# The sample rows' first projections moved into the prompt attention's last turn, the scan's first tile projected in the sample's stage, and the sample's convolution laid on 96 partitions

## The diff under test

The sample's rows are loaded into the prompt attention's x buffer after its last tile, squared by ScalarE ahead of turn 6, turned by 8 matmuls ahead of turn 7, and projected on q, k and v inside turn 7 in two groups of 32 matmuls; the results stay in PSUM banks 1 and 2. The key cache is loaded there too. The sample's stage begins with copies from these banks; behind its own work TensorE projects tile 0 of the scan on x, B, C and dt (32 matmuls), whose rows and norm factor are loaded at the start of that stage. The scan's stage takes these results from PSUM. The sample's convolution runs on 96 partitions (8 rows by 12 blocks of 128 channels) from host-laid weights, after tile 0's taps instead of ahead of its front, and its dt steps are put between those of tile 0. In the next stage, 8 loads of 16 rows take the place of one load of the sample's x, and B and C come from the same scratch tensor.

```diff
                 keep(t + 3)
+            sp.dma_start(k_cache, io["cache_swa_k"].rearrange("b s n -> s b n")).then_inc(cache_in, 16)
+            sp.wait_ge(x_seen.sem, x_seen.last(TILES))
+            sp.dma_start(x[0:DEC, :], io["x_sample"]).then_inc(x_in.sem, 16)
             with sp.Fori(TILES - 3, TILES) as t:
...
 
-            def turn(t, u, v, first=False):
+            def own_rows():
+
+                pe.wait_ge(x_in.sem, x_in.this(TILES))
+                pe.wait_ge(own_diag_ready, 1)
+                pe.wait_ge(front_fills.free[0], front_fills.at("xT0", TILES))
+                for b in range(DB):
+                    ins = nc.tensor.matmul(psum[0][:, b * DEC:(b + 1) * DEC], x[0:DEC, b * P:(b + 1) * P], own_diag, start=True, stop=True)
+                ins.then_inc(own_turned, 1)
+
+            def own_project(bank, name, col, n):
+
+                pe.wait_ge(own_hT_ready, 1)
+                pe.wait_ge(front_fills.free[bank], front_fills.at(name, TILES))
+                for b in range(DB):
+                    for j in range(4):
+                        nc.tensor.matmul(psum[bank][32 * j:32 * j + DEC, 0:n], own_hT[:, b, :], w_qkv[:, b, col + j * n:col + (j + 1) * n],
+                                         start=(b == 0), stop=(b == DB - 1), skip_group_check=True)
+
...
@@ -427,12 +455,16 @@
                     project(2, 0, u)
                 mix(t, 1, first)
                 turn_p(t, 2, first)
+                if own:
+                    own_project(1, "xT1", 0, 256)
                 if front:
                     project(2, 1, u)
                     turn_q(u)
                 turn_back(t, 0)
                 mix(t, 2, first)
                 turn_p(t, 3, first)
+                if own:
+                    own_project(2, "p0", D, P)
                 if front:
...
             with pe.Fori(1, TILES - 2) as t:
                 turn(t, t + 1, t + 2)
             turn(TILES - 2, TILES - 1, None)
-            turn(TILES - 1, None, None)
+            own_rows()
+            turn(TILES - 1, None, None, own=True)
...
+            act.wait_ge(x_in.sem, x_in.this(TILES))
+            nc.scalar.activation(junk[0:DEC, :], x[0:DEC, :], ACT.Square, accum_out=own_ms).then_inc(own_ms_ready, 1)
             turn(TILES - 2, TILES - 1, None)
             turn(TILES - 1, None, None)
...
+            pool.wait_ge(own_ms_ready, 1)
+            nc.gpsimd.tensor_scalar(own_ms, own_ms, 1.0 / D, EPS, ALU.mult, ALU.add)
+            pool.drain()
+            nc.gpsimd.tensor_tensor(own_rstd, own_ms, half[0:DEC, :], ALU.pow).then_inc(own_rstd_ready, 1)
             for t in range(TILES - 2, TILES):
                 factor(oms, orstd, oms_ready, orstd_ready, t)
...
                     outputs(t - 1, 1)
                 softmax_top(t, 1, first)
+                if own:
+                    dve.wait_ge(own_turned, 1)
+                    nc.vector.tensor_tensor(own_hT[:], psum[0][:, 0:DB * DEC].rearrange("p (b t) -> p b t", b=DB),
+                                            gain[:, :, None].broadcast_to([P, DB, DEC]), ALU.mult).then_inc(own_hT_ready, 1)
                 totals(t, 0)
                 softmax_top(t, 2, first)
                 totals(t, 1)
...
-            turn(TILES - 1, None, None)
+            dve.wait_ge(own_rstd_ready, 1)
+            nc.vector.tensor_scalar(own_diag, ident[0:DEC, 0:DEC], own_rstd, None, ALU.mult).then_inc(own_diag_ready, 1)
...
             sp.dma_start(v_cache[:], io["cache_swa_v"].rearrange("b s n -> s b n")).then_inc(cache_in, 16)
             sp.dma_start(mask[:], io["strip_mask"]).then_inc(strips_in, 16)
             sp.dma_start(own[:].rearrange("p i b -> p (i b)"), io["strip_own"]).then_inc(strips_in, 16)
+            sp.dma_start(shared["tile_hT"][:].rearrange("p b t -> p (b t)"), io["hT"][0:P, :]).then_inc(tile_in, 16)
+            sp.dma_start(shared["tile_rstd"][:], io["rstd"][0:P, :]).then_inc(tile_in, 16)
 
             for new, old in (("s_swa_k", "cache_swa_k"), ("s_swa_v", "cache_swa_v")):
                 sp.dma_start(io[new][:, 0:WINDOW - 1, :], io[old][:, 1:WINDOW, :]).then_inc(copied, 16)
...
-            pe.wait_ge(x_in, 16)
-            pe.wait_ge(diag_ready, 1)
-            for b in range(DB):
-                ins = nc.tensor.matmul(psum[0][:, b * DEC:(b + 1) * DEC], x[:, b * P:(b + 1) * P], rstd_diag[:], start=True, stop=True)
-            ins.then_inc(x_turned, 1)
-            pe.wait_ge(hT_ready, 1)
-            project(1, w_qkv, 0, 256).then_inc(projected, 1)
-            project(2, w_qkv, D, P).then_inc(projected, 1)
-
-            pe.wait_ge(cache_in, 32)
...
+            pe.wait_ge(tile_in, 32)
+            for bank, col, n in ((2, D, BANK), (3, D + BANK, BANK), (0, D + 2 * BANK, BANK), (1, D + CONV_DIM, SSD_HEADS)):
+                for b in range(DB):
+                    nc.tensor.matmul(psum[bank][:, 0:n], shared["tile_hT"][:, b, :], w_zx[:, b, col:col + n], start=(b == 0), stop=(b == DB - 1))
+            pe.drain()
...
-            dve.wait_ge(rstd_ready, 1)
-            nc.vector.tensor_scalar(rstd_diag[:], ident[0:DEC, 0:DEC], rstd[:], None, ALU.mult).then_inc(diag_ready, 1)
-            for j in range(STRIPS):
-                nc.vector.tensor_copy(bias[strip(j, HEADS)], shared["bias_row"][:])
-                nc.vector.tensor_copy(sink[strip(j, HEADS)], shared["sink_col"][:])
-            dve.wait_ge(x_turned, 1)
-            nc.vector.tensor_tensor(hT[:], psum[0][:, 0:DB * DEC].rearrange("p (b t) -> p b t", b=DB),
-                                    gain[:, :, None].broadcast_to([P, DB, DEC]), ALU.mult).then_inc(hT_ready, 1)
-            dve.wait_ge(projected, 1)
...
-            for e in (hT_in, rstd_in, stored):
-                sp.sem_inc(e.sem, 16)
-            load(0)
+            sp.sem_inc(hT_in.sem, 32)
+            sp.sem_inc(rstd_in.sem, 32)
+            sp.sem_inc(stored.sem, 16)
             sp.dma_start(rate[:], io["a_log"].broadcast_to([P, NH])).then_inc(loaded, 16)
             sp.dma_start(dt_bias[:], io["dt_bias"].broadcast_to([P, NH])).then_inc(loaded, 16)
             sp.dma_start(skip[:], io["d_skip"].broadcast_to([P, NH])).then_inc(loaded, 16)
-            sp.dma_start(past[:], io["state_conv"]).then_inc(own_loaded, 16)
-            for k in range(CONV - 1):
-                sp.dma_start(weights[:, k, :], io["conv_w"][k:k + 1, :].broadcast_to([DEC, CONV_DIM])).then_inc(own_loaded, 16)
+            sp.dma_start(io["own_x"], own_x).then_inc(own_x_stored, 16)
+            sp.dma_start(own_past[:, 0:CONV - 1, :], io["own_past"]).then_inc(own_loaded, 16)
+            sp.dma_start(own_conv[:], io["own_conv"]).then_inc(own_loaded, 16)
             sp.dma_start(io["s_conv"][:, 0:CONV - 2, :], io["state_conv"][:, 1:CONV - 1, :]).then_inc(own_stored, 16)
             sp.dma_start(io["s_conv"][:, CONV - 2, :], own_x).then_inc(own_stored, 16)
             sp.dma_start(io["gates"], own_zx[:, 0:D]).then_inc(own_stored, 16)
-            sp.wait_ge(own_weighed, 1)
-            sp.dma_start(last_weight, io["conv_w"][CONV - 1:CONV, :].broadcast_to([DEC, CONV_DIM])).then_inc(own_last_in, 16)
-            sp.dma_start(own_bias, io["conv_b"].broadcast_to([DEC, CONV_DIM])).then_inc(own_last_in, 16)
+            sp.wait_ge(own_x_stored, 16)
+            sp.dma_start(own_past[:, CONV - 1, :], io["own_x"].rearrange("b (j c) -> (b j) c", c=P)).then_inc(own_loaded, 16)
             load(1)
             sp.wait_ge(own_dt_ready, 1)
             sp.dma_start(io["dts"], own_raw[:]).then_inc(own_stored, 16)
             sp.wait_ge(own_cv_ready, 1)
-            sp.dma_start(io["rows2"], cv_own[:, 0:D]).then_inc(own_stored, 16)
-            sp.dma_start(io["bcs"], cv_own[:, D:CONV_DIM]).then_inc(own_stored, 16)
+            sp.dma_start(io["own_cv"].rearrange("b (j c) -> (b j) c", c=P), cv_own).then_inc(own_stored, 16)
...
+            def carried(name, u):
+
+                _, full = begin(name, u)
+                pe.sem_inc(full, 1)
+
...
-                if front:
+                if front and not back:
+                    for name in ("x0", "x1", "x2", "dt"):
+                        carried(name, u)
...
+            def rates():
+
+                act.wait_ge(loaded, 48)
+                nc.scalar.activation(rate[:], rate[:], ACT.Exp).then_inc(rates_ready, 1)
+
+            def own_exp():
+                act.wait_ge(own_neg_ready, 1)
+                nc.scalar.activation(own_e[:], own_neg[:], ACT.Exp).then_inc(own_e_ready, 1)
+
+            def own_log():
+                act.wait_ge(own_u_ready, 1)
+                nc.scalar.activation(own_neg[:], own_u[:], ACT.Ln).then_inc(own_log_ready, 1)
+
+            def own_silu():
+                act.wait_ge(own_convolved, 1)
+                nc.scalar.activation(cv_own, cv_own, ACT.Silu).then_inc(own_cv_ready, 1)
...
-            act.wait_ge(loaded, 48)
-            nc.scalar.activation(rate[:], rate[:], ACT.Exp).then_inc(rates_ready, 1)
-            act.wait_ge(own_neg_ready, 1)
```

(96 more changed lines are left out.)

74 lines of the change are left out of this document (31 added, 43 removed).

## The program it belongs to

```python
def sample_layer(x, cache_k, cache_v, ssm, conv, mk, mv, lp, rel_bias):
    b, t, _ = x.shape
    h = rmsnorm(x, lp['norm_mix_w'])
    q, k, v, z, xbc, dt_raw = split_in(h @ lp['w_in'])      # 1024 | 256 | 256 | 1024 | 1536 | 16 columns
    ...
    kk = jnp.concatenate([cache_k, k.reshape(b, t, ATT_KV_HEADS, ATT_HEAD_DIM)], axis=1)
    vv = jnp.concatenate([cache_v, v.reshape(b, t, ATT_KV_HEADS, ATT_HEAD_DIM)], axis=1)
    ...
    o_att = sink_attention(qh, kk, vv, rel_bias_logits(dist, rel_bias), mask, lp['attn_sinks']).reshape(b, t, ATT_WIDTH)
    xpad = jnp.concatenate([conv, xbc], axis=1)
    xs, dt, bs, cs = ssd_inputs(causal_dwconv(xpad, lp['conv_w'], lp['conv_b']), dt_raw, lp['dt_bias'])
    A = -jnp.exp(lp['a_log'].astype(jnp.float32))
    y, new_ssm = ssd_recurrent(xs, dt, A, bs, cs, ssm)
    ...

def prompt_layer(x, mem, lp, rel_bias):
    h = rmsnorm(x, lp['norm_mix_w'])
    q, k, v, z, xbc, dt_raw = split_in(h @ lp['w_in'])
    # sliding-window attention in blocks of 128 rows, then the scan in chunks of 128 rows:
    xs, dt, bs, cs = ssd_inputs(causal_dwconv(xpad, lp['conv_w'], lp['conv_b']), dt_raw, lp['dt_bias'])
    y, ssm_state = ssd_chunked(xs, dt, A, bs, cs)
    ...
```

## Where the time went without the edit

| | |
|---|---|
| Time, median of 3 (lowest to highest) | 4105.17 us (4099.78 to 4105.4) |
| The profiled execution's own time, its span | 4112.63 us, 4110.9 us |
| Prompt attention | about 0 to 380 us |
| Sample's attention | about 380 to 428 us |
| Scan | about 428 to 761 us |
| Memory keys and values, sample's scan step | from about 761 us |
| Busy over the span | PE 75%, DVE 60%, ACT 32%, POOL 32% |
| Mean granted TensorE clock | 0.882 of full speed |

### Its profile

One profiled execution on the slowest core, in us unless ns is written; L12 is line 12 of the kernel. 1 busy time (PEld: TensorE's weight loads), 2 busy tenths in 40 slices (PEclk: granted clock), 3 DMA queues, 4 the chain that ended last, 5 costly groups with the idle time before them and its releaser, 6 DMA issues.

```text
span 4110.9 us, 50741 instructions
## 1 busy us (share of the span) xinstructions
PE 3098.2 (75%) x15987; PEld 1433.4 (35%) x15987; DVE 2457.8 (60%) x5528; ACT 1313.5 (32%) x3938; POOL 1317.7 (32%) x1194
## 2 busy tenths in 40 slices
PE   7887789776797777788787768876698666666665
PEld 3444345443353333334353323423334221122211
DVE  2444565522566888645567984546777754558874
ACT  2443233100243334223344432424223322223331
POOL 0000243000243333234343443334333333434442
PEclk9998899788898999899798889988899889788887
DMA  6111000556999999999999999999999999999997
GB/s 218 41 36 60 18 21 10 203 193 241 376 402 416 402 418 385 374 419 420 413 419 406 401 400 419 420 413 419 381 413 397 394 419 419 413 417 417 415 395 301
DMA packets 250407, 1350.96 MB, mean 329 GB/s; under 512 B 30347, under 2 KB 57812, under 8 KB 116612
## 3 DMA queue, kind: packets, MB, share of 16 engines
q0 software_dynamic: 148608, 1082.20, 64.3%
q1 hardware_dynamic: 100836, 265.79, 17.4%
q10 hardware_dynamic: 720, 0.00, 0.0%
HBM read 1314.46 MB, written 35.60 MB: 328 GB/s over the span
## 4 chain that ended last, share of the span: by engine, by line
DMA 29%; DVE 17%; PE 17%; ACT 5%; issue 4%; DVEq 3%; ACTq 1%; POOL 0%; SPq 0%; POOLq 0%
DMA ex_ring<-in_expert_uv,ex_idx 25%; DVE ex_ring L3484 9%; PE psum L2774 7%; PE psum L3027 4%; ACT ex_diag L3186 2%; PE psum L3046 2%; PE psum L2750 1%; DMA pair_p<-scratch_mixed 1%; DMA ex_chunk<-in_read_wq 1%; DVEq L3487 1%; ACT ex_weight L3181 1%; ACT ex_dots L3177 1%; DVE ex_top_at L3379 1%; ACTq L3182 1%; PE psum L3094 1%
## 5 line engine op out<-in xcount | busy, mean ns | idle before, releaser
L2691 POOL DMA_INDIRECT ex_ring<-in_expert_uv,ex_idx x1024 | 1165.1, 1138 | 1925.3 <-PE psum L2774 1686.4
L2774 PE MATMUL psum<-ex_ring,ex_diag 64*64 64x512 f32 x8192 | 1223.5, 721 | 724.8 <-ACT ex_diag L3186 705.9
L3484 DVE CUSTOM_DVE_ANT_0 ex_ring<-ex_ring,ex_x_rows 128x1024 f32<-128x1024 f32 x1024 | 1246.9, 1225 | 767.8 <-DMA ex_ring<-in_expert_uv,ex_idx 683.7
L2774 PEld LDWEIGHTS psum<-ex_ring,ex_diag 64*64 64x64 f32 x8192 | 299.7, 151 | 1400.0 <-ACT ex_diag L3186 956.6
L3177 ACT ACTIVATE ex_dots<-ex_dots 128x2 f32<-128x2 f32 x512 | 104.2, 203 | 1799.0 <-DVEq L3487 1798.1
L3186 ACT ACTIVATE ex_diag<-ex_unit,ex_weight 128x64 f32<-128x64 f32 x1024 | 300.5, 340 | 35.3
L2750 PE MATMUL psum<-ex_xT,ex_chunk 128*128 128x256 f32 (+2 forms) x1280 | 280.0, 365 | 4.9 <-DMA ex_chunk<-in_route_wq 3.6
L2750 PEld LDWEIGHTS psum<-ex_xT,ex_chunk 128*128 128x128 f32 x1280 | 214.2, 203 | 173.1 <-issue 153.0
L3181 ACT ACTIVATE ex_weight<-ex_gates,ex_dots 128x1 f32<-128x1 f32 x1024 | 246.3, 287 | 36.9 <-issue 1.7
L3027 PE MATMUL psum<-ex_chunk,pair_turned_rows 128*128 128x512 f32 (+1 forms) x512 | 241.7, 611 | 4.6 <-DMA ex_chunk<-in_w_out 4.6
L1202 PE MATMUL psum<-w_zx,ssd_hT 128*128 128x512 f32 (+1 forms) x480 | 185.2, 543 | 17.8 <-DMA ssd_hT<-scratch_hT 17.4
(11 more groups left out here) (522 smaller groups left out, 3386.9 us busy)
## 6 DMA issues: line engine op xcount, KB each, us to landing
ex_chunk<-in_route_wq SPq DMA_DIRECT2D x80, 512.0 KB
ex_chunk<-in_w_out SPq DMA_DIRECT2D x64, 512.0 KB
ex_ring<-in_expert_uv,ex_idx POOLq DMA_INDIRECT x1024, 15.9
ex_chunk<-in_read_wq SPq DMA_DIRECT2D x32, 512.0 KB
ex_chunk<-in_w_mo SPq DMA_DIRECT2D x32, 512.0 KB
w_zx<-in_w_in SPq DMA_DIRECT2D x1, 10304.0 KB, 36.6
ex_chunk<-in_zx_blocks SPq DMA_DIRECT2D x20, 512.0 KB
w_out<-in_w_out SPq DMA_DIRECT2D x2, 4096.0 KB
```

The source lines that it names most:

```text
L2691: nc.gpsimd.indirect_dma_start(out=ring[:, n % RING, :], out_offset=None, in_=io["expert_uv"], in_offset=bass.IndirectOffsetOnAxis(ap=idx[ ...
L2774: ins = nc.tensor.matmul(psum[r][c * HP:(c + 1) * HP, :], diag[half, q % 3, s, :], ring[half, n % RING, D + c * BANK:D + (c + 1) * BANK], ...
L3484: nc.vector.tensor_tensor_reduce(ring[:, n % RING, 0:D], ring[:, n % RING, 0:D], x_rows[:, tile % 3, :], 1.0, 0.0, ALU.mult, ALU.add, dots ...
```

## A guess before measuring

The prediction took the barrier-linked path from the sample's stage to the scan's first taps as the bound. Opening 6 us later, wait 22.7 shorter, convolution 1 and loads 2.5 gave 13 us less: 4092 us, range 4080 to 4107.

## On the chip

Faster: a run takes 0.61% less time than it did.

| | before | after |
|---|---|---|
| Time, median (lowest to highest), 5 runs of each | 4104.73 us (4099.78 to 4105.4) | 4079.86 us (4064.83 to 4084.92) |
| The profiled execution's own time, its span | 4112.63 us, 4110.9 us | 4081.74 us, 4079.9 us |
| Mean granted TensorE clock | 0.882 | 0.885 |

The ratio is 0.9939, with an interval of 0.9922 to 0.9957: the changed kernel is faster by 25 us (18 to 32). The forecast was 13 us less.

A forecast was written before the change was run, and what follows sets the result against it.

The forecast's parts named there:

- The mechanism that was forecast: Stages follow each other over barriers, so shortening the path from the sample's stage to the scan's loop reaches the end whole.
- the sum: Whole kernel: 6 - 22.7 + 1 + 2.5, or 13 us less.
- 14 us go from the head of the sample's stage, and a colder TensorE clock takes 2 of them back.: Sample's stage: about 14 of 16 us ahead of the cache's keys go; a colder clock costs 2 us.
- The same work costs 7 us in turn 7.: Attention's turn 7: the sample's 11.4 us of TensorE work, partly at full clock and partly in waits, adds 7 us.
- The scan's stage opens 6 us later.: Scan's stage: opens near 434.5 instead of 428.3, after some 22 us of tile 0's projection, 6 us later.
- The part of the reasoning on the end of the sample's stage: Sample's stage: TensorE's work, ended at 415.7, ends about 5 us earlier, then carries some 22 us of tile 0's projection.
- The wait shrinks from 33.2 to 10.5 us.: Scan's stage, opening to first taps: constants' landing plus some 4 us of small steps remain, saving 22.7 us.
- The constants were forecast to land 7 us after the opening: Scan's stage: the constants still land only 6.8 us after it opens, at 435.06.
- Seven more load issues cost 2.5 us in the memory stage.: Memory stage: seven more load issues ahead of the wait that ends at 792.72 cost 2.5 us.
- The sample's convolution behind the taps costs 1 us.: Scan's stage: the sample's convolution, placed behind the taps, costs 1 us.

The follow-up runs named there:

- second profile: The changed kernel run again, unchanged, beside the kernel before: 4080.76 us against 4099.66, ratio 0.9951 (0.9934 to 0.9967).
- three forms and four comparisons: The changed kernel 0.9939, run again 0.9951, without the move of the sample's rows 0.9941, with two loads swapped 0.9940, each against the kernel before.
- three profiles of kernels without the change: The kernel before, the same run again (ratio 1.0003), and the same with only two buffers moved (ratio 1.0000).

## Afterwards

### Why the direction was right and the size about half

**In short.** The forecast was 4092 us, 13 us less. Measured were 4079.86 us, 25 us less (18 to 32), and 20 us less (14 to 27) in a second comparison. The mechanism that was forecast is there, and by count it is worth 12 us. Two steps failed. The cost of the sample's work in the attention, put at 7 us, was 13.5 us in one profile and 16.7 in the other; errors of other terms cancelled this, which was luck. And the sum took everything outside its terms as unchanged, while some 10 us of the measured gain lie in none of them. That second step is what the size was missed by. For about 3 of these 10 us the profiles show the place; their cause and the rest stay open.

**The main cause.** The kernel is faster because the scan's first taps no longer wait. From the opening of the scan's stage to GpSimd's first tap there were 33.4 us, and there are 7.7 us now: 25.7 us less. The work that filled the wait did not vanish. TensorE does tile 0's projection in the stage before, which puts off the opening of the scan's stage by 9.9 us (14.9 in a second profile), and the sample's convolution runs later, beside tile 0's taps. From a common point in the attention, VectorE's copy of tile 2's keys and values, to the opening of the last stage, 825.0 us became 810.9 (815.0 in the second profile).

**The wait had two causes side by side, and this is what made the two parts worth something only together.** In the kernel before, TensorE's projection of tile 0 started at 433.15 and took 24.80 us, to 457.95. Beside it VectorE and ScalarE did the sample's dt steps and convolution on 8 partitions, which VectorE does ahead of tile 0 in its program. These lines are of the kernel before:

```profile
453.36 1.75 DVE L1655 TENSOR_TENSOR own_weights<-own_weights,own_past 8x1536 f32<-8x1536 f32 x1
...
455.14 1.48 ACT L1437 ACTIVATE own_weights<-own_weights 8x1536 f32<-8x1536 f32 x1 [8.06 <-DVE own_weights L1655]
...
457.21 1.41 DVE L1522 TENSOR_SCALAR ssd_xbc<-psum,ssd_rstd 128x512 f32<-128x512 f32 x2 [2.10 <-DMA ssd_rstd<-scratch_rstd]
```

VectorE ends the sample's convolution at 455.1, waits 2.1 us for tile 0's norm factor, whose load ScalarE issues only behind its own part of the sample's steps, and takes tile 0 at 457.21, less than a microsecond before TensorE is through. With the projection moved away and the sample's steps left in front, the wait was still 30.0 us, the stage opened 10.8 us later, and the kernel took 4100.5 us against 4103.3, no difference that can be told. With the sample's steps moved away and the projection left, the wait was 33.3 us; the kernel took 4095.1 us, 10 us less (5 to 14), of which the count finds 2.7. With both moved, in three forms and four comparisons, the ratio was 0.9939 to 0.9951.

The prediction, point by point:

**"14 us go from the head of the sample's stage, and a colder TensorE clock takes 2 of them back."** The net was 14.7 us, not 12. From the opening of that stage to VectorE's first step behind the products with the values there were 35.9 us, and there are 21.2 (13.8 us less in the second profile). All 16.1 us ahead of the cache's keys went, and 1.4 us came back behind them: turning the keys takes 3.33 us instead of 1.97, and the granted clock up to the end of TensorE's own work there was 0.85 instead of 0.91. While TensorE then projected tile 0 it was 1.00, the 2.4 GHz level, and the 32 matmuls took 22.56 us.

**"The same work costs 7 us in turn 7."** This step was sized wrongly. From the copy of tile 7's keys and values to the opening of the sample's stage 43.0 us became 51.7, so turn 7 grew by 8.7 us, and another 4.9 us (8.0 in the second profile) came ahead of turn 6, from a wait that the prediction had not looked for: ScalarE squares the sample's rows ahead of turn 6 of its program, and those 32 KB are issued 0.6 us behind the 1 MB of the key cache, on the same queue. They landed 12 us later, and ScalarE stood for 13.5 us. By the Trainium skill, "DMA: Bandwidth & Descriptors", section "Queues, rings and completion order", each DMA engine takes the descriptors of one ring in order, and a transfer's semaphore lands only after that engine's earlier writes. The trace agrees in that the rows took 12.0 us behind the big load and 9.0 us ahead of it. With the two loads swapped ScalarE stood for 9.9 us, and the distance between the copies of keys and values of tiles 6 and 7 was 42.85 us, against 47.84 in the changed kernel and 42.95 in the one before. So 14.7 us left the sample's stage and 13.5 came back in the attention (13.8 and 16.7 in the second profile): the move of the sample's rows is worth nothing. With that part taken out of the changed kernel the counted length was 811.1 us and the ratio 0.9941, against 810.9 and 815.0, and 0.9939 and 0.9951, with it. Made alone it gave a counted length of 824.9 us against 825.0.

**"The scan's stage opens 6 us later."** By the first profile's clock it is 3.75 us, but that profile's attention was ahead by 6.2 us before anything of the change had run. Counted from the common point it is 9.9 us, and 14.9 in the second profile. Of the 3.9 us over the forecast, 6.6 were lost in the attention by the step above and 2.7 won back at the head of the sample's stage. The part of the reasoning on the end of the sample's stage held: TensorE's 11 us of idle time there took up half of the projection, which is why moving 22.6 us into it puts the opening off by 11.2 us (from 306.8 to 318.0 us behind the common point, in two kernels that both have the sample's rows moved and differ in the projection alone).

**"The wait shrinks from 33.2 to 10.5 us."** It shrank to 7.7. The constants were forecast to land 7 us after the opening, as before, and had landed after 4.3 us at the latest (436.16 less 431.85): ScalarE starts the step that needs them right behind a table load, without a wait for them. In the kernel before tile 0's turned rows, 512 KB, are issued ahead of them, and that load went with the projection. In the kernel with the sample's rows alone moved, which still has it, ScalarE waits for the constants and starts 8.1 us after the opening. Part of the 7.7 us is a cold clock: behind a pause of 4.58 us TensorE's 12 transposes ahead of the taps took 2.82 us at a granted clock of 0.50, against 1.53 us at 1.00 before.

**"Seven more load issues cost 2.5 us in the memory stage."** The sample's step there begins 1.7 us later, counted from the stage's opening. From that opening to the one of the last stage there were 184.9 to 185.1 us in three profiles of kernels without the change, and 185.0 us in the changed kernel, 186.9 in its second profile. But the kernel that has the convolution and its loads as before, beside the other two parts, also took 186.1 us. So up to 2 us may be lost there, and that the load issues cost them is not shown.

**"The sample's convolution behind the taps costs 1 us."** Near, by the rows around it. Its instructions on 96 partitions take 1.7 us of VectorE, from 459.12 on, when the last of tile 0's taps is through. VectorE's copy of tile 0's sums now follows its last dt step by 2.46 us (458.57 to 461.03) instead of 1.59 (479.88 to 481.47), so 0.9 us of it shows. The sample's dt steps between tile 0's put off VectorE's first tap, and from the first tap to ScalarE's SiLU 18.42 us became 18.95, another 0.5 us. In the stretch from the first tap to the last stage neither can be told: it took 482.2 to 486.0 us in kernels with the convolution moved and 483.1 to 484.7 in those without. By the Trainium skill, "VectorE: DVE Perf Modes", section "The TRN2 errata — SBUF-src ops pay a fixed extra latency per instruction", a float32 tensor_tensor addition takes (N + 151) / 0.96 ns for N elements of each partition. The rows agree: 1.75 us for the addition on 8x1536 (1.757 by the formula), and 0.69 us for the multiplication on 96x512, which does four taps at once:

```profile
459.12 0.69 DVE L1709 TENSOR_TENSOR own_past<-own_past,own_conv 96x512 f32<-96x512 f32 x1
```

**The sum.** The terms' errors cancel: the counts of the two profiles give 14.1 and 10.1 us less, 12 in the mean, beside a forecast of 13. The measured times give 25 us (18 to 32) and 20 us (14 to 27). So the mechanism that was forecast pays for about half of the gain, and some 10 us more are in none of its terms. A leftover stands in every kernel that has some part of the change: between 4 us (the sample's rows alone) and 11 us (the whole change) less were measured than counted, each with an interval of 5 to 8 us to both sides, against about 1 us or less in the kernel before run again and in the one with nothing but the buffers of the turned rows and the norm factor moved.

What is known of it: the first turns, ahead of the common point, took 117.8 to 120.9 us in three profiles of kernels without the change and 114.0 to 118.5 us in seven with some part of it, 3.7 us less in the mean. Of this, 2.8 us stand between the copies of keys and values of tiles 0 and 1. There TensorE waits for tile 1's rows: 1.77 to 2.44 us in the three profiles without the change, 1.01 to 1.77 in three with a part of it, and 0.68 in the other four. Behind the wait of 0.68 us the 8 matmuls that follow took 3.70 us, behind the longer ones 5.19 to 6.75. The changed kernel is on both sides, with 0.68 and 1.77 us in its two profiles, and the instructions of these turns are the same in all kernels, so that the change brings the shorter wait is not shown. The last stage took 3148.2 to 3165.0 and 3144.8 to 3160.6 us, 1.4 us less in the mean, which is less than it spreads. Together these would be about half of the leftover.

The addresses of these buffers do not make it: with them alone moved the ratio was 1.0000 (0.9990 to 1.0010), which leaves room for 4 us at most. Nor does the comparison lean to one side by more than that: the kernel before against itself gave 1.0003 (0.9993 to 1.0013). Where these 10 us come from stays open.

### What to carry to other kernels

Where an engine waits long, list every chain that runs beside the wait and where each ends. Two that end nearly together, as here at 457.2 and 457.95 us, are one bottleneck: shortening either leaves the wait nearly as it was, and a part that looks worthless alone may be half of a gain. A small load that an engine needs soon goes ahead of a bulk load on its queue, or into a place in the program where its landing isn't waited for. And an offset between two profiles is first looked for ahead of the change: count from a point that both share, and take a second profile of the kernel before, if 10 us are at stake in 4100.

### What the runs showed of the hardware that was not expected

- 32 KB issued 0.6 us behind a 1 MB load landed 12 us after their issue (13.9 us in a second profile). Issued just ahead of it they still took 9.0 us, 301.87 to 310.91, while the sample's rows at the head of a quiet stage had taken about 2 us in the kernel before. In both of these kernels the store of a tile's turned rows, 512 KB, is issued on the same queue 1 to 2 us ahead of the 32 KB, and no run has them without it.
- In the attention's second turn a wait for a load and a low clock go together. Where TensorE had waited 2.44 us for tile 1's rows (the kernel before), the granted clock was 0.50 (the 1.2 GHz level) from 48 to 52 us, and 8 matmuls took 6.75 us. In the changed kernel's first profile, with a wait of 0.68 us, it was 1.00 there, and the same 8 took 3.70 us. In its second profile, with 1.77 us, they took 5.19. One program thus starts the attention's third tile 2 to 3 us apart in two executions. The windows of the first profiles, the kernel before and then the changed one:

```profile
48.00:52.00 4.00, 4.00 (x6) 1.38 (x5) 0.00 (x0) 0.00 (x0) 0.00 (x0) 0.50 1.24 62
```

```profile
48.00:52.00 4.00, 4.00 (x18) 1.69 (x14) 1.84 (x6) 1.36 (x7) 0.00 (x0) 1.00 1.41 53
```

- The last stage of one and the same kernel took 3165.0 us in one profile and 3148.2 in another. A single pair of profiles can't place a difference of 10 us in it.
